# One layer of a hybrid backbone: attention begins after the values, gates, modulation and bias loads stand elsewhere, the halo is on GpSimd

## The chip, the cores and the metric

The kernel runs on all 8 cores of one Trainium2 chip. Every core runs the same program on its own share of the data and none waits for another. The metric is the time of the slowest core, in microseconds (us). Each core has TensorE (matmuls, PE in the profile), VectorE (DVE), ScalarE (ACT), GpSimd (POOL), SyncE (SP) and 16 DMA engines. In this kernel each engine works through its own list of instructions in order, and waits on semaphores.

## What is computed

One layer over two groups of tokens with shared weights: 16 prompts of 256 tokens (with their own modulation vector), and 2 samples of 1024 tokens on a grid, which also attend to 256 cached context tokens.

```python
h = modulate(rmsnorm(x, g_mix_pre), sh1, sc1)          # sh, sc, gt: silu(cond) @ w_mod + b_mod
qa, ka, va, qb, kb, vb = project(h, w_in)
# prompts: full self attention, heads a (8) and b (8 on 2 KV heads, with sinks)
# samples: a = 8x16 neighbourhood with position bias + context,
#          b = +-128 window with rope and sinks + context
x = x + gt1 * rmsnorm(concat(rmsnorm(oa), rmsnorm(ob)) @ w_out, g_mix_post)
h = modulate(rmsnorm(x, g_ffn_pre), sh2, sc2)
u = conv3(h @ w_up)                                    # three taps along the tokens
x = x + gt2 * rmsnorm((silu(u_gate) * u_val) @ w_down, g_ffn_post)
```

The new keys and values of the prompts are outputs too.

## The kernel before

A core has two prompts (512 tokens, 4 row tiles of 128: xP), 256 own sample tokens (xO) with a window of 768 rows around them for keys and values, and two halo rows (xH), the neighbours that the three taps need at both ends. Features stand on the partitions: hT_P and hT_W are the modulated, transposed rows of prompts and window, h2T those of the FFN.

`schedule()` writes one list, SCHED, and all engines walk it: each does its part of a step and skips the rest, so the list is the order of every engine. Steps are tuples. `nq`, `nr`, `nx` are the three parts of a row tile's RMS norm (squares, root, scaling into xn), `tp` and `t2` its transpose. `K`, `kv`, `qa`, `qb`, `V` are the prompts' projections, `KT` transposes of keys. `qk u` and `pv u` are scores and outputs of attention unit u: 0 to 15 are the prompts' 16 head pairs, 16 to 51 the own tokens' units, in eight head pairs of four units (c0, c1 over the context, b1, b2 over the window, for heads b, which come first) or five (c0, c1, u1, u2, u3, for heads a). `fin n` normalises pair n: ScalarE makes the reciprocal of the sums in Rb by a log and an exp, VectorE multiplies into OT, GpSimd squares into sq. `gn` (every four pairs) sums the squares and scales into OTnP or OTnO. `attn(lo, hi)` makes a list of steps: step k has qk of unit k, pv of unit k - 2 and what ends with it. Between them the schedule puts other work: `kaW`, `qaO`, `qbO`, `kbW`, `vbW`, `vx`, `vaW` (projections of the window, the list wp), `wo y hf` (output projection of row tile y, half hf; y is 0 to 3 for prompts, 4 and 5 for own rows, 6 for the halo), `rs` and `res` (root, residual add), and `up 0` to `up 2`, the first FFN products.

The product with w_mod comes in 12 blocks of 512 columns. Blocks 0 to 3 (`cm`) give shift and scale of the first norm, 6 to 9 those of the second, 4 and 5 (`gt 4`, `gt 5`) the first gate, 10 and 11 the second. The late blocks share two buffers, wm0 and wm1: a block's DMA is issued once the block two before it has been used. The gate rows go to DRAM and come back as Gbc, broadcast to all partitions, which the residual path of `wo` needs.

All large loads are issued by GpSimd into one queue and are cast from float32 to bfloat16 on the way: w_mod, the projections, the window's rows, wo, the mask SWM, the biases HB (one load of 580 KB for each head pair of heads a, two buffers HB0 and HB1), the 22 up-weights wu and the down-weights wd. They are issued where GpSimd's walk of SCHED comes to them. HB of pairs 2 and 3 is issued in the branch `fin`, behind two up-weights, after a wait for the last score (u3) of the pair whose buffer it takes. TensorE begins the FFN with `up 0` and then runs 44 products with taps on VectorE.

Lines of the profile that matter: L485 transposes, L493 projections, L545 and L553 w_mod products, L569 and L604 scores, L585 and L590 the matmuls that add HB and SWM, L621 and L650 outputs, L683 gn, L697 wo, L658 the FFN's up product.

## Time and profile before

| | |
|---|---|
| runs of the kernel | 466.93 us median of 3 (466.45 to 468.94) |
| the profiled execution | 462.51 us, its span 461.4 us on core 6 |
| spans of the cores | 455.6 to 461.4 us |
| busy: PE, DVE, ACT, POOL | 361.5, 221.8, 187.3, 117.6 us |
| queue of GpSimd's loads | 43.11 MB, 56.5% of 16 DMA engines' span |
| sizes of one load (as written) | w_mod block 1,024 KB, up-weight 512, down-weight 512, HB 580.5, wo 2,048, SWM 193.5 |

Busy time is the time in which an engine executes. It does not tell which engine sets the end: a wait that a row names does, if the engine is on the path. The granted clock is the share of TensorE's full 2.4 GHz; 0.5 is 1.2 GHz, and a value between is a mixture of the two over the stretch. A row's bracket tells how long the engine was idle just before and what ended it.

### The profile page before, as it was taken

Reading aid. Unit: us, or ns where it says so; the run is one execution under the profiler, and the core shown is the slowest. Engines: PE = TensorE matmul, PEld = TensorE weight load, DVE = VectorE, ACT = ScalarE, POOL = GpSimd, SP = SyncE. Lnnn points to the kernel's source line nnn. Section 1 sums busy time; section 2 is a strip of 40 time slices with the busy share of each in tenths; the row PEclk is TensorE's granted clock in tenths of the full one; section 3 lists DMA queues with packets and bytes.
Section 4 is the critical chain, followed back from the end, with each engine's and each line's share of the span. In section 5 each row is a group of like instructions: output and inputs, shape, how many; then the busy total and the mean of one; then the engine's idle time right before and its main releaser. Section 6 shows DMA issues by size and latency. Waiting matters only on the chain.

```text
span 461.4 us, 7213 instructions; the slowest of 8 cores (455.6 to 461.4 us)
## 1 busy us (share of the span) xinstructions
PE 361.5 (78%) x2556; PEld 191.7 (42%) x2556; DVE 221.8 (48%) x375; ACT 187.3 (41%) x336; POOL 117.6 (25%) x147
## 2 busy tenths in 40 slices
PE   0303997698989777783637795999999999999995
PEld 0202552354654233342213242656555565544442
DVE  1302123556543404672316366697778777732232
ACT  5400132655664352552312245665545545331211
POOL 8100311013743101322011410275554333400000
PEclk9999999789999887998757698999999999999999
DMA  7999999208808994999994009389999300011112
GB/s 170 196 149 174 172 207 316 94 1 167 143 1 119 164 208 88 163 167 168 168 170 80 16 1 193 82 131 154 166 174 186 61 0 1 0 47 45 47 47 91
DMA packets 21915, 54.54 MB, mean 118 GB/s; under 512 B 1770, under 2 KB 3050, under 8 KB 21620
## 3 DMA queue, kind: packets, MB, share of 16 engines
q0 software_dynamic: 16528, 43.11, 56.5%
q1 hardware_dynamic: 5352, 10.97, 7.3%
q8 instruction: 21, 0.34, 0.3%
q14 instruction: 14, 0.11, 0.1%
HBM read 88.26 MB, written 5.78 MB: 204 GB/s over the span
## 4 chain that ended last, share of the span: by engine, by line
PE 59%; DMA 20%; DVE 7%; ACT 5%; issue 5%; POOL 3%; another core or an unknown queue 0%; DVEq 0%; ACTq 0%; POOLq 0%; SPq 0%
PE pp L658 23%; PE pp L728 12%; PE pp L493 11%; DMA wka<-w_a 10%; DMA HB<-nabias 5%; PE pp L697 4%; DMA Gbc<-gscr 2%; DMA wm<-w_mod 2%; PE pp L650 2%; PE pp L485 1%; DMA gscr<-bg 1%; DVE OTnP L1079 1%; PE pp L604 1%; DVE xO L986 1%; DVE xn L942 1%
## 5 line engine op out<-in xcount | busy, mean ns | idle before, releaser
L658 PE MATMUL pp<-h2T,wu 128*128 128x260 bf16 (+1 forms) x704 | 116.9, 328 | 1.8 <-ACT h2T L897 1.8
L658 PEld LDWEIGHTS pp<-h2T,wu 128*128 128x128 bf16 x704 | 68.4, 97 | 48.7 <-issue 3.1
L851 ACT ACTIVATE PT<-pp 128x516 bf16<-128x516 f32 (+5 forms) x52 | 41.7, 812 | 71.1 <-PE pp L604 53.7
L905 ACT ACTIVATE ta<-pp,cst_s 128x772 f32<-128x772 f32 x44 | 43.4, 993 | 45.3 <-PE pp L658 45.3
L1240 POOL TENSOR_TENSOR aT<-ta,ta 128x772 bf16<-128x772 f32 x22 | 40.1, 1823 | 76.4 <-DVE ta L1116 58.1
L728 PE MATMUL pp<-wd,aT 128*128 128x512 bf16 x264 | 57.1, 379 | 0.2 <-POOL aT L1240 0.2
L1113 DVE SCALAR_TENSOR_TENSOR ta<-pp,cst_s,ta 128x771 f32<-128x771 f32 x44 | 44.8, 1019 | 20.1 <-ACT ta L905 20.0
L1116 DVE SCALAR_TENSOR_TENSOR ta<-pp,cst_s,ta 128x771 f32<-128x771 f32 x44 | 44.9, 1021 | 4.6
L1207 POOL TENSOR_TENSOR sq<-OT 128x256 bf16<-128x256 f32 (+1 forms) x24 | 16.7, 697 | 102.2 <-DVE OT L1064 102.2
L728 PEld LDWEIGHTS pp<-wd,aT 128*128 128x128 bf16 x264 | 25.8, 98 | 31.4 <-issue 0.5
L485 PE MATMUL pp<-identb,xn 128*128 128x128 bf16 (+1 forms) x136 | 13.5, 258 | 28.7 <-DVE xn L942 22.0
L1064 DVE TENSOR_TENSOR OT<-pp,Rb 128x256 f32<-128x256 f32 (+1 forms) x24 | 10.1, 423 | 32.6 <-ACT Rb L872 32.6
L816 ACT ACTIVATE fyjunk<-pp 128x512 bf16<-128x512 f32 x12 | 7.1, 597 | 43.2 <-PE pp L728 43.2
L485 PEld LDWEIGHTS pp<-identb,xn 128*128 128x128 bf16 (+1 forms) x136 | 10.3, 117 | 33.6 <-issue 33.5
L545 PE MATMUL pp<-sT,wm 128*128 128x2 bf16 x256 | 7.9, 165 | 19.1 <-DMA wm<-w_mod 17.4
L585 PE MATMUL pp<-HB,identb 128*128 128x452 bf16 (+2 forms) x24 | 7.4, 399 | 18.9 <-DMA HB<-nabias 18.5
L908 ACT ACTIVATE ta<-ta 128x772 f32<-128x772 f32 x22 | 18.5, 839 | 4.1 <-DVE ta L1116 4.0
L975 DVE TENSOR_TENSOR fytmp<-pp,Gbc 128x512 f32<-128x512 f32 x12 | 8.2, 686 | 20.0 <-ACT fyjunk L816 20.0
L697 PE MATMUL pp<-wo,OTnP 128*128 128x512 bf16 x64 | 16.9, 411 | 0.0
L1131 POOL DMA_DIRECT2D wm<-w_mod x12 | 9.1, 764 | 30.3 <-PE pp L545 26.5
L545 PEld LDWEIGHTS pp<-sT,wm 128*128 128x128 bf16 x256 | 7.7, 101 | 20.7 <-issue 20.2
L1140 POOL DMA_DIRECT2D wu<-w_up x22 | 12.6, 577 | 13.7 <-PE pp L697 13.7
(181 smaller groups left out, 504.9 us busy)
## 6 DMA issues: line engine op xcount, KB each, us to landing
wm<-w_mod POOLq DMA_DIRECT2D x12, 1024.0 KB, 17.3
wu<-w_up POOLq DMA_DIRECT2D x22, 512.0 KB, 12.0
wd<-w_down POOLq DMA_DIRECT2D x11, 512.0 KB, 15.8
HB<-nabias POOLq DMA_DIRECT2D x4, 580.5 KB, 15.4
xP<-xp SPq DMA_DIRECT2D x4, 512.0 KB, 9.1
xws<-xw POOLq DMA_DIRECT2D x4, 512.0 KB, 71.1
wo<-w_out POOLq DMA_DIRECT2D x1, 2048.0 KB, 18.2
Gbc<-gscr SPq DMA_DIRECT2D x2, 1024.0 KB, 11.3
```

What stands on the lines that cost most here:

```text
L485: ins = pe.e.transpose(out=psb[b][:, o * 128:o * 128 + p], in_=xn[i % 2][0:p, kc * 128:(kc + 1) * 128], identity=identb[0:p, 0:p])
L493: ins = pe.e.matmul(pb, lhsT=lhsT(kc), rhs=rhs(kc), start=(kc == 0), stop=(kc == 7))
L658: ins = pe.e.matmul(pu[:, lo:hi], lhsT=wu[g % NWU][:, kc, gv, :], rhs=h2T[:, kc, lo:hi], start=(kc == 0), stop=(kc == 7))
L697: ins = pe.e.matmul(ps[BANKS[st][0]][0:p, :], lhsT=o_, rhs=wo[:, c, hf * 512:(hf + 1) * 512], start=(c == 0), stop=(c == 7))
L728: ins = pe.e.matmul(pd[:, hf * 512:(hf + 1) * 512], lhsT=aT[:, g, c0:c0 + 128], rhs=wd[:, g, hf * 512:(hf + 1) * 512], start=(g == 0), sto ...
L851: act.e.activation(out=PT[u % 4][:, :, 0:width], in_=src, func=AF.Exp).then_inc(act_attn.h, act_attn.tick(("exp", u)))
L905: act.e.activation(out=ta[g % 2][gv][:], in_=pp[UP_PP[u % 4]][:, 0:NH2], func=AF.Identity, bias=cbT[:, ch:ch + 1], scale=cwT[:, ch, 1:2]). ...
L908: act.e.activation(out=ta[g % 2][0][:], in_=ta[g % 2][0][:], func=AF.Silu).then_inc(act_ffn.h, act_ffn.tick(("silu", g)))
L1113: dve.e.scalar_tensor_tensor(out=t_[:, 1:NH2], in0=pu[:, 0:NH2 - 1], scalar=cwT[:, ch, 0:1], in1=t_[:, 1:NH2], op0=ALU.mult, op1=ALU.add). ...
L1116: dve.e.scalar_tensor_tensor(out=t_[:, 0:NH2 - 1], in0=pu[:, 1:NH2], scalar=cwT[:, ch, 2:3], in1=t_[:, 0:NH2 - 1], op0=ALU.mult, op1=ALU.a ...
L1207: pool.e.tensor_tensor(out=sq[:, n % 4, 0:w], in0=o_, in1=o_, op=ALU.mult).then_inc(pool_sq.h, pool_sq.tick(n))
L1240: pool.e.tensor_tensor(out=aT[:, g, :], in0=ta[g % 2][0][:], in1=ta[g % 2][1][:], op=ALU.mult).then_inc(pool_a.h, pool_a.tick(g))
```

## The change

1. **Start of the prompts' attention.** It begins right after V. The four `qb` steps (projection of heads b) stand in attention steps 0 to 3, and unit 4 + k waits only for its own `qb`. The norms of the window's six row tiles are spread over the steps: squares of tile 4 + j in step j + 1, root in j + 2, scaling in j + 3, transpose in j + 4. The modulations of hT_W stand at steps 6 and 9; wp begins at step 7.
2. **Gates and modulation.** `gt 4` and `gt 5` stand among the kaW, `cm 6` and `cm 7` among the last projections of that stretch, `cm 8` and `cm 9` at steps 2 and 9 of the own attention (before: cm 6 to 9 at steps 10, 18, 26, 34). The loads of blocks 4 and 5, KT_C and V_C are issued directly behind the window's rows, SWM at the first score; wo only after `qaO 3`, which now comes before qbO.
3. **Biases.** HB0 and HB1 wait for the last prompts' score and not its output. HB of pairs 2 and 3 is issued at the score u3 of pairs 0 and 1, no longer in `fin` behind up-weights. Up-weights go two at a time at pairs 18, 19, 21, 22, 23.
4. **End of the own attention.** `wo` of the prompts begins two steps sooner; `gt 10` and `gt 11` are put around the last t2, ahead of the last `gn`; the FFN's modulation of the prompts (`m2P`) is in two halves, one for each prompt.
5. **Tail and halo.** The steps of wo 6, 4, 5 are written in another order with roots (`rs`) of their own, after both halves of the next tile. The halo's residual add and its norm's scaling go to GpSimd, its squares to ScalarE.
6. **Small loads and stores.** Prompt tiles 1 and 3 are loaded from ScalarE's queue; the stores of the b heads' keys and values follow the last V.

```diff
-            upto = (k - 1) * len(wp) // (len(pa) - 2)
...
+    more = {k: [("qb", k)] for k in range(4)}
+    for j in range(6):
+        for d, x in ((1, ("nq", 4 + j)), (2, ("nr", 4 + j)), (3, ("nx", 4 + j)), (4, ("tp", 4 + j))):
+            more.setdefault(j + d, []).insert(0, x)
+    more[6].append(("mod", 1, 0))
+    more[9].append(("mod", 1, 1))
...
+    s += more[len(oa) - 1] + [("gt", 10)] + more[len(oa) + 1] + [("gt", 11)] + oa[-1] + [("m2P", 1)]
+    s += [("wo", 6, 0), ("wo", 6, 1), ("wo", 4, 0), ("wo", 4, 1), ("rs", 6), ("res", 6), ("wo", 5, 0), ("rs", 4), ("res", 4), ("nq", 14), ("wo", 5, 1)]
+    s += [("nr", 14), ("nx", 14), ("nq", 15), ("rs", 5), ("nr", 15), ("nx", 15), ("up", 0), ("res", 5), ("t2", 6), ("nq", 16), ("nr", 16), ("nx", 16), ("up", 1), ("t2", 4), ("up", 2), ("t2", 5)]
...
+        for jc in (4, 5):
+            pool.wait_ge(pe_cm, ("cm", jc - 2))
+            load_mod(jc)
...
+            elif k == "qk" and st[1] >= NUP and unit_of(st[1])[1:] in ((0, "u3"), (1, "u3")):
+                pool.wait_ge(pe_qk, st[1])
+                load_hb(unit_of(st[1])[1] + 2)
...
-                if n >= NUP + 4 and n < NUP + 6:
-                    i = n - NUP - 4
-                    pool.wait_ge(pe_qk, NUP + UNITS_O.index((i, "u3")))
-                    load_hb(i + 2)
...
+            elif st == ("res", 6):
+
+                pool.wait_ge(l_xh, "in")
+                pool.wait_ge(act_y, ("yrs", 6))
+                pool.wait_ge(dve_y, ("yst", 6))
+                pool.e.tensor_scalar_mul(out=ytmp2[:], in0=ytmp2[:], scalar1=smY[0:2, 2, 3:4]).then_inc(pool_halo.h, pool_halo.tick("t"))
+                pool.wait_ge(pool_halo, "t")
+                pool.e.tensor_tensor(out=xH[:], in0=xH[:], in1=ytmp2[:], op=ALU.add).then_inc(pool_halo.h, pool_halo.tick("x"))
```

**GpSimd, the loads around the later biases.** Before, from the load of w_mod block 9 on (wm1 and wm0 are blocks 9 and 10, wu the up-weights, sq the squares of a pair, HB0 and HB1 the biases of pairs 2 and 3):

```order
L1131 DMA wm1_106<-w_mod 128x4x1024
L1207 TENSOR_TENSOR sq_101<-OT1_96 128x258
L1140 DMA wu4_69<-w_up 128x2048
L1140 DMA wu5_70<-w_up 128x2048
L1137 DMA HB0_134<-nabias 128x2322
L1131 DMA wm0_105<-w_mod 128x4x1024
L1207 TENSOR_TENSOR sq_101<-OT1_96 128x258
L1140 DMA wu6_71<-w_up 128x2048
L1140 DMA wu7_72<-w_up 128x2048
L1137 DMA HB1_135<-nabias 128x2322
```

And of the changed kernel, from the load of block 11 (wm1) on:

```order
L1145 DMA wm1_106<-w_mod 128x4x1024
L1223 TENSOR_TENSOR sq_101<-OT0_95 128x258
L1154 DMA wu0_65<-w_up 128x2048
L1154 DMA wu1_66<-w_up 128x2048
L1223 TENSOR_TENSOR sq_101<-OT0_95 128x258
L1154 DMA wu2_67<-w_up 128x2048
L1154 DMA wu3_68<-w_up 128x2048
L1151 DMA HB0_134<-nabias 128x2322
L1223 TENSOR_TENSOR sq_101<-OT1_96 128x258
L1151 DMA HB1_135<-nabias 128x2322
```

Eight up-weights and block 10 stood ahead of the last bias; now four up-weights do, and the last w_mod block is in front of all of them.

**VectorE, from the first OT of the prompts' attention to the first modulation of hT_W.** Before (OT are a pair's outputs, junk the squares of a norm, xn the scaled rows, hT_W the copy of a transpose and its modulation), the modulation stood ahead of every OT:

```order
L934 SCALAR_TENSOR_TENSOR junk_113,smN_51<-xws3_90 128x1024
L924 COPY hT_W_63<-pp3 128x8x128
L942 TENSOR_SCALAR xn1_112<-xO_54,smN_51 128x1024
L945 TENSOR_SCALAR hT_W_63<-hT_W_63,AB_50 128x384 x8
L1064 TENSOR_TENSOR OT0_95<-pp2,Rb0_102 128x256
L942 TENSOR_SCALAR xn0_111<-xws2_89,smN_51 128x1024
```

And of the changed kernel:

```order
L1076 TENSOR_TENSOR OT0_95<-pp2,Rb1_103 128x256
L955 TENSOR_SCALAR xn0_111<-xO_54,smN_51 128x1024
L1076 TENSOR_TENSOR OT1_96<-pp2,Rb0_102 128x256
L1091 SCALAR_TENSOR_TENSOR OTnP_99<-OT0_95,cst_s_43,rg_104 128x256 x4
L947 SCALAR_TENSOR_TENSOR junk_113,smN_51<-xws3_90 128x1024
L955 TENSOR_SCALAR xn1_112<-xO_54,smN_51 128x1024
L937 COPY hT_W_63<-pp3 128x8x128
L958 TENSOR_SCALAR hT_W_63<-hT_W_63,AB_50 128x384 x8
```

Five OT and the first four OTnP now stand ahead of the modulation that the first kaW reads.

**TensorE, the end of the own attention.** Before, in a row:

```order
L650 MATMUL pp<-PT_94,ones_45 64x258 x2
L683 MATMUL pp<-sq,onesb 128x258 x4
L553 MATMUL pp<-wm_105,sT 2x512 x8
L553 MATMUL pp<-wm_106,sT 2x512 x8
L485 MATMUL pp<-identb,xn_112 128x128 x8
L697 MATMUL pp<-wo,OTnO 2x512 x16
```

And of the changed kernel:

```order
L654 MATMUL pp<-PT_94,ones_45 64x258 x2
L556 MATMUL pp<-wm_105,sT 2x512 x8
L488 MATMUL pp<-identb,xn_112 128x128 x8
L556 MATMUL pp<-wm_106,sT 2x512 x8
L687 MATMUL pp<-sq,onesb 128x258 x4
L701 MATMUL pp<-wo,OTnO 2x512 x16
```

The sum of squares (sq) moved from the front of the gate products (wm) to behind them, directly ahead of the output projection that needs its result.

## Rows read from the trace of the kernel before

**Rows 1.** The page, part 2: 40 equal slices, in tenths.
```profile
PE   0303997698989777783637795999999999999995
DMA  7999999208808994999994009389999300011112
```

**Rows 2.** Windows: stretch, length, busy of PE, PEld, DVE, ACT, POOL, clock, DMA share, GB/s.
```profile
72.14:153.84 81.70, 69.03 (x537) 37.34 (x538) 42.31 (x99) 44.85 (x85) 25.50 (x38) 0.94 0.55 116
153.84:247.40 93.56, 60.48 (x645) 29.80 (x644) 34.92 (x72) 34.78 (x67) 15.29 (x24) 0.82 0.91 153
247.40:261.39 13.99, 7.78 (x29) 2.75 (x28) 6.56 (x11) 3.26 (x8) 6.23 (x5) 0.69 0.46 77
261.39:288.82 27.43, 21.41 (x98) 8.89 (x97) 17.23 (x43) 14.09 (x41) 2.25 (x5) 0.84 0.41 86
288.82:399.00 110.18, 109.97 (x680) 65.97 (x681) 86.55 (x86) 59.46 (x66) 48.55 (x40) 1.00 0.59 99
```

**Rows 3.** Waits, 154 to 262: who waited for whom, in total, times, longest.
```profile
PE pp L585 <- DMA HB<-nabias: 18.5, 2, 10.0
...
PE pp L650 <- DVE OT L1064: 8.9, 5, 5.6
...
DVE ytmp L962 <- DMA Gbc<-gscr: 8.4, 1, 8.4
...
PE pp L590 <- DMA SWM<-swmask: 3.2, 1, 3.2
PE pp L683 <- POOL sq L1207: 3.2, 2, 2.9
```

**Rows 4.** Timeline of GpSimd: start, length, instruction.
```profile
206.87 0.55 POOL L1137 DMA_DIRECT2D HB<-nabias  x1
...
215.67 0.55 POOL L1137 DMA_DIRECT2D HB<-nabias  x1
```

**Rows 5.** Shorter windows, and a DMA issue (KB each, us to landing).
```profile
80.00:100.00 20.00, 14.37 (x101) 7.50 (x102) 12.36 (x25) 13.31 (x26) 1.97 (x2) 0.74 0.18 66
160.00:165.00 5.00, 4.59 (x41) 2.17 (x40) 0.29 (x1) 3.22 (x6) 0.00 (x0) 0.59 1.04 170
185.00:190.00 5.00, 4.02 (x38) 2.02 (x38) 4.38 (x7) 1.99 (x4) 2.08 (x3) 1.00 1.08 175
109.09:153.84 44.75, 41.10 (x353) 23.69 (x354) 22.22 (x57) 25.32 (x47) 19.09 (x29) 1.00 0.67 104
...
wm<-w_mod POOLq DMA_DIRECT2D x12, 1024.0 KB, 17.3
```

**Rows 6.** Timelines of TensorE and ScalarE, 65 to 94.
```profile
65.08 7.07 PE L493 MATMUL pp<-wva,hT_P 128*128 128x512 bf16 x32
...
85.99 0.39 PE L569 MATMUL pp<-QT_P,KT_P 64*128 64x256 bf16 x4 [0.95 <-DVE QT_P L921]
...
93.39 2.67 PE L493 MATMUL pp<-hT_W,wka 128*128 128x384 bf16 x8
...
76.03 1.06 ACT L799 ACTIVATE junk_a<-xws 128x1024 bf16<-128x1024 f32 x1 [3.19 <-DMA xws<-xw]
```

**Rows 7.** Groups by line and shape, 72 to 154: busy us, mean ns, idle before.
```profile
L851 ACT ACTIVATE PT<-pp 128x1024 bf16<-128x1024 f32 x16 | 16.3, 1021 | 13.3 <-PE pp L569 13.2
L872 ACT ACTIVATE Rb<-Rb 128x256 f32<-128x256 f32 x16 | 6.7, 416 | 1.5
...
L1079 DVE SCALAR_TENSOR_TENSOR OTnP<-OT,cst_s,rg 128x256 bf16<-128x256 f32 x16 | 7.5, 530 | 3.1 <-ACT rg L882 3.1
...
L934 DVE SCALAR_TENSOR_TENSOR junk<-xws 128x1024 bf16<-128x1024 f32 x2 | 2.4, 1222 | 2.3 <-DMA xws<-xw 2.3
...
L553 PE MATMUL pp<-wm,sT 128*2 128x512 bf16 x16 | 3.6, 379 | 0.0
```

**Rows 8.** The page's groups by line, and the halo's add in VectorE's timeline.
```profile
L1240 POOL TENSOR_TENSOR aT<-ta,ta 128x772 bf16<-128x772 f32 x22 | 40.1, 1823 | 76.4 <-DVE ta L1116 58.1
...
270.91 0.73 DVE L986 SCALAR_TENSOR_TENSOR xH<-ytmp,smY,xH 2x512 f32<-2x512 f32 x1
```

114 lines of the change are left out of this document (61 added, 53 removed).

## The prediction

> **What bounds the kernel now.** I read the views from coarse to fine. The 40 slices [rows 1] give the three regions: a head in which the DMA engines are full and TensorE waits for weights, a middle, and from slice 26 on a TensorE that is full at its upper clock. The windows [rows 2] put numbers on it. The prompts' stretch (72.14 to 153.84) is 81.70 us with TensorE busy for 69.03. The own tokens' attention (153.84 to 247.40) is 93.56 us with only 60.48 busy and a mean granted clock of 0.82, so busy time itself is stretched there. The handover to the last output projections (247.40 to 261.39) is 13.99 us with 7.78 busy, and the tail of projections, norms and transposes (261.39 to 288.82) is 27.43. The FFN from 288.82 on is TensorE alone (109.97 of 110.18). The change touches nothing in the FFN, so it is worth what it does ahead of 288.82.
>
> The list of waits [rows 3] says what the own attention waits for: 18.5 us in two waits for the position biases HB, 8.9 us (5.6 at once) for a normalised output OT that VectorE had ready late because it stood behind 8.4 us of waiting for the gate rows Gbc, and 3.2 us for SWM. None of these is arithmetic. The biases are late because of where their DMA is issued: HB for pair 2 is issued at 206.87 behind two up-weights, HB for pair 3 at 215.67 behind a w_mod block and two more up-weights [rows 4], all in one queue, which moves some 170 GB/s at a DMA share of 1.04 [rows 5].
>
> **The prompts' stretch: +1 us.** Attention now starts straight after the values. V ends on TensorE at 72.15 (65.08 + 7.07), so the first score falls from 85.99 [rows 6] to about 72.3. I count nothing of those 13.7 us as a gain, since the projections of the own tokens need hT_W, and its norms are now interleaved one per attention step. ScalarE sets that pace. A step costs it an exp of 1.02 and two Rb passes of 0.42 [rows 7], together 1.85. In steps 1 to 6 that is 11.1. Three norm squares at 1.06 and the reading of their sum (3.6, [rows 6]), five pairs of one-column roots (2.5) and three evictions, two of half an exp's width and one of its whole (2.2), are estimates by the nearest shapes and make it 19.4, less some 2.4 because neighbours overlap by about 0.1: 17. The first own row has landed at 76.0 [rows 6] and sits behind all weights now as before, so step 6 leaves ScalarE at about 93.5. VectorE then has, in this order, four OTnP at 0.53, a square of 1.22, the scaling of xn, the copy to hT_W, and the first piece of the modulation [rows 7], as the second piece of the order above shows: 2.1 + 1.2 + 0.75 + 0.7 + 0.35 = 5.1. First kaW at 98.7, where it was 93.39 [rows 6].
>
> From its first kaW to the first own score the kernel before takes 153.84 - 93.39 = 60.4. Now five steps of scores and outputs are already done (5 x 0.9 = 4.5), two transposes too (1.2), and the two modulation blocks cm 6 and 7 come in (2 x 0.8): 56.3, with waits as before. 98.7 + 56.3 = 155.0 against 153.84. Bounds: 93.4 + 56.3 = 149.7 if ScalarE's steps hide the norms after all, and 159 if each ordinary wait grows by half. The gates (3.6 for 16 matmuls, [rows 7]) only move inside this stretch, and what hides them is nothing: they are TensorE time in both.
>
> **The own attention: -33 us.** From 93.56 I take: the HB waits, 18.5; of the 5.6 behind Gbc the part over an ordinary handover of 0.9, 4.7; SWM, 3.2; cm 6 and cm 7, moved out, 1.6. Each of these waits also leaves TensorE at its lower level: after SWM the window 160 to 165 has a clock of 0.59 with 4.59 of 5 us busy [rows 5]. I count about 20 us of working time at the lower level behind the four waits, 8 behind SWM, 5 behind Gbc, 3 and 4 behind the two HB waits, worth half: 10, and take 9. That leaves 56.6. New waits come in: TensorE no longer pauses, so VectorE and ScalarE (34.92 and 34.78 busy in this window, [rows 2]) have 60 us for what they had 94 for. I add 2.5 at the pair ends and 1.5 for cm 9, which stands in TensorE's queue at step 9. Sum 60.6, so the last output is at 215.6.
>
> **Is the queue able to do that?** It must be asked, as the biases are hidden only while it is. A w_mod block of 1,024 KB [rows 5] takes 6.2 us at 170 GB/s, an up-weight of half that 3.1, HB 3.5, wo of twice that 12.4. The two w_mod blocks for the gates, KT_C, V_C and SWM now follow the own rows at once and are in by about 101; the queue then idles till TensorE has used a block. Block 6 goes out at about 110 (gate 4 done), 7 at 124, wo at 130, all in by 148 with Gbc beside them; 8 lands at about 154, the first two HB at 162, 9 at 168, 10 at 175, 11 at 181, four up-weights at 194, HB of pair 2 (issued at its slot's last score, 188) at 198, HB of pair 3 at 201. Wanted: block 8 at 156, block 9 at 168 (the 1.5 above), HB of pair 2 at step 28, 155 + 46 = 201, and of pair 3 at 210. So 3 us of slack on the first bias and 9 on the second. POOL itself is no obstacle: all that stands ahead of HB there is a sum of squares.
>
> One rule speaks against this. Rows first: between 185 and 190 VectorE was busy for 4.38 of 5 us and the DMA share was 1.08 at 175 GB/s [rows 5], so a busy VectorE did not starve the queue. The Trainium skill (SBUF — State Buffer, section "SBUF: two separate sides") says that a DMA issued from GpSimd needs descriptors which GpSimd cannot write while VectorE runs an instruction in a two-port mode. By the row this costs nothing; by that rule each issue could lose up to one VectorE instruction. It would come out as a rival, priced below.
>
> **Handover: -6 us.** Before: last output, a wait for the squares, gn, two gate blocks of which the second waits for its DMA, the norm of the last prompt rows, t2: 13.99. Now both blocks landed long before and gate, t2, gate (1.8 + 0.6 + 1.8, by [rows 7]) cover the 2.9 us to the squares [rows 3]. Then gn 0.6, ScalarE's two passes 1.0, four OTnO 1.7 and 0.3 of handover are bare: 8.0.
>
> **Tail: +1.5 us.** The six output blocks stay at about 13.1. The halo's root now stands behind the squares of wo 4 on ScalarE, 10.6 after the stage's start where it was 7.4. Then GpSimd does what VectorE did: before, two halves of 0.73 for 2 x 1024 [rows 8]. No row shows GpSimd on this shape; a product of two tensors on 128 x 772 takes it 1.82 [rows 8], 2.4 ns a column, so 2.4 for the add over 1024 and between 0.7 (VectorE's own rate) and 2.4 for the scaling, 3.1 to 4.8; I take 3.7, since one input is read and not two. The halo's square moves to ScalarE, and the square of wo 5 and three roots queue behind it. Against this VectorE loses 3.3 us of halo work. Walking it through: transpose 6 at 19.8 after the start (was 14.8), transpose 4 at 23.6 (was 21.2), FFN at 28.9 (was 27.4). From -3, if freeing VectorE is what counts, to +5.
>
> **Head and FFN: 0.** Two of the xP loads go out from ScalarE's queue and the K/V stores of the small heads go out later; the head ends on wka's landing and neither changes the bytes ahead of it by more than the stores, which come after it.
>
> **Sum.** +1 - 33 - 6 + 1.5 = -36.5, from the profiled execution's 462.5 to 426.0. The runs' median is 466.93, 4.4 above the profiled one, so the forecast is **430.5 us**.
>
> **Rivals.**
> 1. The queue stays last. With 3 us of slack, a queue that is 8 us behind (gates later, Gbc dearer) makes HB of pair 2 wait 5 and leaves TensorE at its lower level: +5 to +10, 438. For: the DMA share of 0.91 over the whole stretch [rows 2]. Against: it would idle for some 20 us between 101 and 130.
> 2. The prompts' stretch gains: kaW at 93 to 95, 425.
> 3. The tail is dearer (5.0 for the halo, then ScalarE's queue): +5, 435.
> 4. Ordinary waits vanish together with the long ones: -6, 424.
> 5. The change doesn't do what it says: the wait for HB turns into one for block 8, 9 or HB again, one queue having the same bytes: +18.5, 449. Against: some 70 us of data stood ahead of the last bias after the first gate, and it now has a longer run-up.
> 6. By the skill's rule on two-port modes, the twelve issues between the gates and the last bias would lose up to 1.22 us each, the longest VectorE instruction of [rows 7]: 15 less the slack of 3, 443.
> 7. Slower than before: from 72 to 216 TensorE works in short pieces between ScalarE's steps and sits at its lower level. About 112 us of full-speed work lie there; if more than 36 us of it moves to the lower level, the gain is gone; with two thirds, 75 more, 505. For: the start of the attention before, 80 to 100, has a clock of 0.74. Against: from 109 to 154, with 3.6 us of short waits in it, it was 1.00 [rows 5].
>
> **Chances.** Forecast 0.50, rival 1 0.15, rival 2 0.11, rival 3 0.10, rival 4 0.07, rival 5 0.04, rival 6 0.01, rival 7 0.02. The range from 419 to 446 holds forecast, 1, 2, 3 and 4 with the bounds of their terms (prompts -5 to +4, queue 0 to +10, tail -4 to +4). Half a per cent, 2.3 us, is about what a measurement of this kernel can tell from no change: faster 0.96, same 0.02 (between rivals 5 and 7), slower 0.02.
>
> **What would show it.** First score near 72.3, first kaW near 98.7, first own score near 155; no wait of over 1 us for HB, SWM or Gbc; clock above 0.95 in the own attention; its last output 60 us after its first score; FFN's full products from about 252. A wait for HB in the list refutes the queue's walk, a first own score under 150 or over 160 the prompts' sum, a tail outside 24 to 32 the halo's.

## The result and the profile after

| | before | changed |
|---|---|---|
| runs | 467.14 us median of 4 (466.45 to 468.94) | 449.51 us median of 4 (448.67 to 450.11) |
| the profiled execution, its span | 462.51, 461.4 on core 6 | 448.67, 447.3 on core 0 |

The ratio is 0.9615, with a 95% interval of 0.9583 to 0.9648. The kernel is 17.6 us faster; 36.6 were forecast, to 430.5, and the range ended at 446. In the profiled executions the gain is 13.8 us: the one of before lay 4.6 under its median, the changed one 0.8. Some executions have the cores of one die at a lower clock and are some per cent longer; all medians, ratios and gains here are of executions without that.

The 40 slices of the changed kernel's page, core 0, answer to [rows 1]:

```profile
PE   0401799858786998788785938999999999999994
PEclk9999999968899799989698969999999999999998
DMA  8999999994759999998888078499999000011121
```

TensorE is full from slice 26 on, as before, but of a shorter span. Between slices 9 and 24 it is still 7 or 8 in most places. The windows of the changed kernel, core 0, columns as in [rows 2], cut at its own stage bounds:

```profile
75.00:101.00 26.00, 17.93 (x147) 9.11 (x149) 13.13 (x25) 20.67 (x44) 6.59 (x7) 0.84 1.03 217
101.00:165.75 64.75, 55.01 (x450) 31.71 (x452) 29.98 (x77) 23.53 (x43) 20.97 (x30) 0.90 0.80 128
165.75:231.50 65.75, 53.90 (x573) 27.14 (x580) 37.02 (x79) 34.43 (x67) 12.30 (x19) 0.92 0.92 133
231.50:243.15 11.65, 4.91 (x31) 1.97 (x29) 6.71 (x11) 4.26 (x9) 6.80 (x7) 0.99 1.02 135
243.15:273.68 30.53, 21.19 (x95) 9.21 (x98) 14.34 (x37) 13.86 (x42) 10.19 (x7) 0.78 0.47 87
273.68:384.00 110.32, 109.41 (x668) 66.07 (x682) 86.71 (x86) 59.58 (x66) 48.63 (x40) 1.00 0.61 98
```

The stretch between the first kaW and the first own score has this row in the kernel before, core 6:

```profile
93.39:153.84 60.45, 55.38 (x454) 30.62 (x454) 32.34 (x82) 32.91 (x61) 24.89 (x37) 0.98 0.56 93
```

It became longer, 64.75 for 60.45, although five attention steps had moved out of it. TensorE stands still for 9.7 us in it (64.75 - 55.01) where it was 5.1, and its clock is 0.90 for 0.98, so that less work keeps it busy as long (55.01 for 55.38). The own tokens' attention (third row) fell from 93.56 to 65.75. Of the 27.8 us, 6.6 are busy time and 21.2 are idle time.

The list of waits for the same two stretches of the changed kernel, and for what follows them up to the FFN, core 0:

```profile
PE pp L496 <- DVE rtmp L1064: 3.2, 1, 3.2
PE pp L496 <- DVE hT_W L958: 2.4, 1, 2.4
PE pp L556 <- DVE KT_W L937: 1.9, 1, 1.9
PE pp L496 <- DVE hT_W L937: 1.6, 1, 1.6
...
PE pp L654 <- DVE OT L1076: 9.0, 6, 2.7
...
PE pp L488 <- POOL xn L1253: 7.2, 1, 7.2
PE pp L701 <- DVE OTnO L1091: 4.9, 1, 4.9
```

The first four are in the prompts' stretch. All are waits for VectorE: for the copy and the modulation that make hT_W, for a bank of a kaW's result ahead of the gate (L556), and for rope's first half. In the own attention the waits for HB (18.5) and SWM (3.2) of [rows 3] are gone and none for a transfer has come in (on core 6 there is one of 0.7 for HB); what is left is 9.0 us for the pairs' outputs OT. The last two are the tail's wait for the halo's row and the handover's for the last OTnO.

GpSimd issues the biases of pairs 2 and 3 at these times, against 206.87 and 215.67 in [rows 4], in front of and not behind up-weights:

```profile
200.76 0.53 POOL L1151 DMA_DIRECT2D HB<-nabias  x1 [2.35 <-PE pp L608]
...
211.72 0.59 POOL L1151 DMA_DIRECT2D HB<-nabias  x1 [3.82 <-PE pp L608]
```

The stages, each as the median over the eight cores of one profiled execution, of the difference between first matmuls (for the own attention's end, the last V_W output), in us. This table is also what the experiments are read by. K is the first K projection. The changed kernel stands in it three times, as "changed", a_again and a_third: no stage differs by more than 1.0 between them, and K to first score and "to up 0" differ most.

| kernel | K to first score | to first kaW | to first own score | own attention | to wo 6 | to up 0 | to down |
|---|---|---|---|---|---|---|---|
| before | 34.6 | 7.4 | 59.9 | 92.8 | 14.2 | 12.1 | 124.6 |
| changed | 22.4 | 26.1 | 64.7 | 65.5 | 11.4 | 12.1 | 127.7 |
| e1_start | 33.8 | 7.4 | 63.3 | 65.8 | 11.2 | 12.1 | 127.6 |
| e2_halo | 21.9 | 25.8 | 64.8 | 65.5 | 11.2 | 12.1 | 124.3 |
| e3_gates | 22.1 | 26.2 | 65.1 | 65.5 | 10.1 | 10.5 | 128.7 |
| b1_hb | 35.9 | 7.4 | 60.1 | 78.2 | 19.3 | 12.5 | 124.7 |
| e4_hb | 22.4 | 26.3 | 65.5 | 71.7 | 11.2 | 12.4 | 127.9 |
| f1_gates_last | 22.2 | 26.2 | 60.1 | 85.9 | 11.2 | 13.0 | 127.8 |
| c1_all | 35.1 | 7.3 | 63.2 | 65.7 | 10.1 | 10.5 | 122.7 |
| c2_ends | 35.2 | 7.4 | 63.9 | 60.0 | 10.1 | 11.9 | 122.7 |
| c2_again | 33.5 | 7.4 | 62.9 | 60.0 | 10.1 | 12.0 | 124.2 |
| d1_mix | 22.1 | 19.5 | 62.7 | 57.5 | 10.1 | 12.0 | 124.2 |
| f2_cm_late | 35.5 | 7.4 | 63.1 | 59.5 | 10.1 | 11.8 | 122.7 |
| f3_mix_late | 22.2 | 19.0 | 62.9 | 61.2 | 10.1 | 12.7 | 124.2 |
| a_again | 22.7 | 26.4 | 64.8 | 65.5 | 11.2 | 13.1 | 127.8 |
| a_third | 22.0 | 26.2 | 64.6 | 65.5 | 11.2 | 12.2 | 128.2 |
| e5_xp | 22.0 | 26.4 | 65.7 | 65.6 | 11.2 | 12.7 | 130.3 |

### The profile page after: what moved, and what is told of

Its sections match the earlier page's. It is cut to its first block, busy times and chain, and to the rows that moved or that the text cites. A ratio compares the mean times of both kernels' runs of the same rounds, so it can differ in the third digit from the quotient of the medians.

```text
span 447.3 us, 7190 instructions; the slowest of 8 cores (441.9 to 447.3 us)
## 1 busy us (share of the span) xinstructions
PE 354.2 (79%) x2522; PEld 191.9 (43%) x2556; DVE 222.0 (50%) x377; ACT 186.9 (42%) x340; POOL 127.1 (28%) x150
## 4 chain that ended last, share of the span: by engine, by line
PE 65%; DMA 10%; DVE 7%; issue 6%; ACT 6%; POOL 4%; DVEq 0%; ACTq 0%; another core or an unknown queue 0%; POOLq 0%
PE pp L662 25%; PE pp L732 13%; PE pp L496 13%; DMA wka<-w_a 10%; PE pp L701 5%; PE pp L654 2%; ACT PT L866 1%; PE pp L608 1%; PE pp L488 1%; PE pp L556 1%; PE pp L625 1%; DVE OTnP L1091 1%; PE pp L573 1%; PE pp L589 1%; DVE OT L1076 1%
## 5 line engine op out<-in xcount | busy, mean ns | idle before, releaser
L866 ACT ACTIVATE PT<-pp 128x516 bf16<-128x516 f32 (+5 forms) x52 | 41.6, 811 | 46.7 <-PE pp L608 27.8
L1223 POOL TENSOR_TENSOR sq<-OT 128x256 bf16<-128x256 f32 (+1 forms) x24 | 19.1, 795 | 89.7 <-DVE OT L1076 87.5
L732 PEld LDWEIGHTS pp<-wd,aT 128*128 128x128 bf16 x264 | 25.8, 98 | 31.4 <-issue 0.5
L488 PE MATMUL pp<-identb,xn 128*128 128x128 bf16 (+1 forms) x136 | 13.1, 253 | 32.2 <-DVE xn L955 25.0
L496 PE MATMUL pp<-hT_W,wka 128*128 128x384 bf16 x64 | 14.1, 376 | 4.1 <-DVE hT_W L958 2.4
L701 PE MATMUL pp<-wo,OTnP 128*128 128x512 bf16 x56 | 15.2, 417 | 1.3 <-issue 1.1
L701 PE MATMUL pp<-wo,OTnO 128*128 128x512 bf16 (+1 forms) x47 | 12.1, 419 | 5.1 <-DVE OTnO L1091 4.9
L548 PEld LDWEIGHTS pp<-sT,wm 128*128 128x128 bf16 x256 | 7.4, 100 | 19.5 <-issue 19.2
## 6 DMA issues: line engine op xcount, KB each, us to landing
wu<-w_up POOLq DMA_DIRECT2D x22, 512.0 KB, 10.1
HB<-nabias POOLq DMA_DIRECT2D x4, 580.5 KB, 10.4
```

The costliest lines, as they stand in the source:

```text
L488: ins = pe.e.transpose(out=psb[b][:, o * 128:o * 128 + p], in_=xn[i % 2][0:p, kc * 128:(kc + 1) * 128], identity=identb[0:p, 0:p])
L496: ins = pe.e.matmul(pb, lhsT=lhsT(kc), rhs=rhs(kc), start=(kc == 0), stop=(kc == 7))
L701: ins = pe.e.matmul(ps[BANKS[st][0]][0:p, :], lhsT=o_, rhs=wo[:, c, hf * 512:(hf + 1) * 512], start=(c == 0), stop=(c == 7))
L732: ins = pe.e.matmul(pd[:, hf * 512:(hf + 1) * 512], lhsT=aT[:, g, c0:c0 + 128], rhs=wd[:, g, hf * 512:(hf + 1) * 512], start=(g == 0), sto ...
L866: act.e.activation(out=PT[u % 4][:, :, 0:width], in_=src, func=AF.Exp).then_inc(act_attn.h, act_attn.tick(("exp", u)))
L1223: pool.e.tensor_tensor(out=sq[:, n % 4, 0:w], in0=o_, in1=o_, op=ALU.mult).then_inc(pool_sq.h, pool_sq.tick(n))
```

## The experiments

**The yardstick.** The changed kernel ran again in the second and the third group of runs. The four groups ran on four chips. The kernel before was at 462.25 in the first group (e1, e2, e3 and b1), at 467.41 in the second, 466.7 in the third and 466.6 in the fourth (f1, f2 and f3). The first and the fourth had no run of the changed kernel.

a_again: 

> The changed kernel itself, beside the others of this group on one chip, as the yardstick of them all. Its ratio to the kernel before was 0.9615; 0.958 to 0.965 is what every theory expects.

Measured: 449.23, ratio 0.9615 (0.9588 to 0.9642).

a_third: 

> The changed kernel again, as the yardstick of this group on its chip. The kernel before stood at 462.25 us in the first group and at 467.41 in the second, so that ratios of different groups need one: 0.9615 if the chips differ in a common factor, above 0.965 where the kernel before is the quicker one, if the difference lies in its waits for transfers.

Measured: 450.14, ratio 0.9656 (0.9624 to 0.9689). So ratios of different groups may be 0.4% apart for the same kernel, and its two intervals overlap. For the first and the fourth group I go by stages.

**The start.** The changed kernel with the start of the kernel before:

```diff
-    more = {k: [("qb", k)] for k in range(4)}
...
+    s += [("qb", 0), ("nq", 4), ("nq", 5), ("qb", 1), ("nr", 4), ("nr", 5), ("nx", 4), ("qb", 2), ("nx", 5), ("nq", 6), ("nq", 7), ("tp", 4), ("qb", 3)]
+    rows_in = [[("tp", 5), ("nr", 6), ("nr", 7), ("nx", 6), ("nq", 8), ("nq", 9)], [("tp", 6), ("nx", 7), ("nr", 8), ("mod", 1, 0)],
+               [("tp", 7), ("nx", 8), ("nr", 9)], [("tp", 8), ("nx", 9)], [("tp", 9), ("mod", 1, 1)]]
...
-        if k >= 7:
+        if k >= 2:
...
```

> The changed kernel with the start of the kernel before: four qb projections and the first norms ahead of the prompts' attention, the own rows' norms, transposes and modulation packed into its first five steps, projections from step 2 on; gates, cm 6 and cm 7 stay inside the stretch, everything from the own tokens' attention on stays as changed. Theory A (the stretch lost its time because one norm stage per step and the modulation stand in ScalarE's and VectorE's queues behind the steps' own work): K projections to first kaW fall back from 49.0 us to 42, first kaW to first own score ends at 61 to 62 (59.8 as before, plus 1.6 for the two modulation blocks), together 10 less: 439 to 441. Rival B (the gates and modulation blocks put into the middle are what lengthens the stretch): first kaW to first own score stays at 65 or grows by the 5.7 of scores and transposes that come back into it, and the time stays at 447 to 450.

Measured: 438.26, ratio 0.9481 (0.9458 to 0.9504). The time is not to be held against 449.5, as this group's chip is the quicker one. From K to the first own score it takes 104.5 where the changed kernel takes 113.2, both as sums of the table's medians: 8.7 us less, with the other stages unchanged. Theory A named the stages rightly: kaW 41.2 after K and not 48.5. But the stretch behind it is 63.3, not 61 to 62. Its row in the windows of this kernel, core 7:

```profile
93.50:157.30 63.80, 57.62 (x520) 32.44 (x520) 33.17 (x86) 32.43 (x61) 23.58 (x35) 0.96 0.81 139
```

Six us idle and a clock of 0.96, for 9.7 and 0.90 of the changed kernel: that is what the early start costs inside the stretch. Against the kernel before the stretch is 3.4 longer. The two modulation blocks are 1.6 of it at the forecast's price, and 1.8 are left, which the next experiment looks for. (A block has 0.94 us in TensorE's timeline, which would make it 1.9 and 1.5.)

**The gates in the middle.** The edit moves the two gates behind the last projection and, with them, all four modulation blocks into the own attention (cm 6 and cm 7 leave the stretch).

```diff
-    wp = [("kaW", c, 0) for c in range(4)] + [("gt", 4)] + [("kaW", c, 1) for c in range(4)] + [("gt", 5)] + ...
+    wp = [("kaW", c, 0) for c in range(4)] + [("kaW", c, 1) for c in range(4)] + ...
...
+    wp += [("vaW", t) for t in range(6)] + [("gt", 4), ("gt", 5)]
...
-    more = {2: [("cm", 8)], 9: [("cm", 9)]}
+    more = {2: [("cm", 6)], 6: [("cm", 7)], 11: [("cm", 8)], 19: [("cm", 9)]}
```

> The changed kernel in which the two gates stand behind the last projection of the own rows, as in the kernel before, and all four modulation blocks in the own tokens' attention, at steps 2, 6, 11 and 19. What counts is the stretch from the first kaW to the first own score, 64.7 in the changed kernel. Theory (only the start lengthens it): it loses the 1.6 of the two modulation blocks, 63.1, range 62.5 to 63.8. Rival (the gates between the kaW, with their handover through VectorE, lengthen it too): 61.5 or less. The time as a whole is expected above the changed kernel's, 455 to 465, as the blocks and with them the biases come later in the queue.

Measured: 467.15, ratio 1.000 (0.9976 to 1.0024). The rival holds: the stretch is 60.1, 4.6 shorter, of which the modulation blocks are 1.6 and the gates' place 3.0, by difference. Much of the 3.0 is the clock: five cores take 60.0 to 60.2 at 0.95 or 0.96 and three 61.5 to 62.1 at 0.90 or 0.91, where all of the changed kernel's take 64.5 to 65.3 at 0.90 to 0.92. And with the gates last the whole gain is gone. The own attention is 85.9 for 65.5. Two waits for transfers in it, core 2, and its window:

```profile
PE pp L548 <- DMA wm<-w_mod: 9.0, 1, 9.0
PE pp L589 <- DMA HB<-nabias: 3.0, 1, 3.0
```

```profile
162.50:252.10 89.60, 66.35 (x641) 31.43 (x641) 37.37 (x81) 34.74 (x67) 14.65 (x22) 0.77 0.85 141
```

The load of modulation block 6 is issued once gate 4 is used, in the changed kernel (core 0), then here (core 2):

```profile
112.92 0.82 POOL L1145 DMA_DIRECT2D wm<-w_mod  x1 [4.11 <-PE pp L556]
```

```profile
161.02 0.75 POOL L1145 DMA_DIRECT2D wm<-w_mod  x1 [4.59 <-PE pp L556]
```

It is asked for 48 us later, TensorE waits for it, everything behind it in the queue is later, and the clock is 0.77 for 0.92. So the gates cost up to 3.0 where they stand and are what pays for the change: they start the chain of blocks, each of which is asked for when the one two before it is used. The edit moved cm 6 and cm 7 too, so it does not part the gates from them; but b1_hb below, with the gates as late and the blocks at their old steps 10 to 34, takes 97.5 for own attention and handover together, and this run 97.1, so the blocks' steps seem to matter little once the gates are late (b1_hb has the old order at the end of the attention). The changed kernel takes 76.9. The expectation of the time, 455 to 465, was too low.

**The biases' issue, alone and taken away.** The kernel before with this edit, and the changed kernel without it. Besides the lines shown both move the up-weights as item 3 of the change does: two at a time at pairs 18, 19, 21, 22 and 23, none at pair 20. So it is the issue of the biases together with two up-weights less ahead of it.

```diff
+            elif k == "qk" and st[1] >= NUP and unit_of(st[1])[1:] in ((0, "u3"), (1, "u3")):
+                pool.wait_ge(pe_qk, st[1])
+                load_hb(unit_of(st[1])[1] + 2)
...
-                if n >= NUP + 4 and n < NUP + 6:
-                    i = n - NUP - 4
-                    pool.wait_ge(pe_qk, NUP + UNITS_O.index((i, "u3")))
-                    load_hb(i + 2)
```

b1_hb: 

> The kernel before with one edit: the biases HB of pairs 2 and 3 are issued as soon as TensorE has used their slot's last score, as the change does, not behind the up-weights of the pair's end; gates, modulation, start and tail as before. Theory A (the place of the issue alone is what made the biases late): the two waits of together 18.5 us vanish, less 2 for what waits next, 450 to 452. Rival B (the queue is late as a whole, by the modulation and gate blocks asked for in the middle of the attention): they shrink by one pair of up-weights each, some 6 us together, 460 to 462.

Measured: 453.52, ratio 0.9806 (0.9772 to 0.984), 8.7 us under the 462.25 of its group. The theory's 450 to 452 and the rival's 460 to 462 were both made against 467; as gains they are 15 to 17 and 5 to 7, and the measured 8.7 lies between, nearer to the rival. The own attention alone is 14.6 shorter. Its waits, core 2:

```profile
PE pp L650 <- DVE OT L1064: 10.1, 6, 5.1
PE pp L590 <- DMA SWM<-swmask: 4.7, 1, 4.7
PE pp L585 <- DMA HB<-nabias: 3.4, 1, 3.4
```

One wait of 3.4 is left of 18.5. Then the handover takes 19.3 where it took 14.2: the last gate block, asked for late, is now what comes last there, with 5.3 us (`PE pp L553 <- DMA wm<-w_mod` in the list of the whole span). That is where 5 us of the gain went.

e4_hb, the opposite edit in the changed kernel: 

> The changed kernel in which only the issue of the biases HB for pairs 2 and 3 goes back to the pair's end, behind two up-weights each, as in the kernel before. Theory (the place of the issue is worth its part in the changed kernel too): issued at 209 and 219 where it was 200.8 and 211.7, with two up-weights of 3.1 us each ahead, landing at 219 and 229 where they are wanted at about 217 and 227: waits of 2 to 3 us each and the clock behind them, 5 to 7 more, ratio 0.972 to 0.977. Rival (the gates and modulation blocks out of the queue were enough): no wait, ratio within 0.003 of the changed kernel's.

Measured: 456.07, ratio 0.9755 (0.9729 to 0.9781) beside 0.9615, 6.8 us above the 449.23 of its group. The theory holds, in one piece and not in two. Issues and wait, core 3:

```profile
209.23 0.55 POOL L1151 DMA_DIRECT2D HB<-nabias  x1
...
220.43 0.56 POOL L1151 DMA_DIRECT2D HB<-nabias  x1
```

```profile
PE pp L589 <- DMA HB<-nabias: 7.0, 1, 7.0
```

So the issue's place is worth 8.7 alone and 6.8 beside the rest, the place of gates and blocks 17 to 18 once the issue is moved. Own attention and handover together are 107.0 before, 97.5 with the issue moved alone, 82.9 with all but the issue moved (e4_hb) and 76.9 with everything. Alone the issue gives 9.5 and the rest 24.1, together 30.1: they overlap by 3.5 only. The rest is the gates and blocks for the most part; the new order at the attention's end is in it with some 3, the handover's 14.2 for 11.2.

**The handover.** The sums and products of gate rows 10 and 11 wait for the last OTnO:

```diff
+                pool.wait_ge(dve_attn, ("otn", 5))
                 pool.wait_ge(l_bg[1], "all")
```

> The changed kernel in which GpSimd's sums and products for gate rows 10 and 11 wait until VectorE has written the last OTnO; nothing else moves, and the gate rows are wanted only by the FFN's end. Theory (the four OTnO instructions took 3.5 us in place of 1.7 because GpSimd's four products ran beside them): OTnO is back at 1.7, the last output projections start 1.8 us sooner, 447.5 to 448. Rival (they are long for another reason): OTnO stays at 3.5 and the time at 449.5.

Measured: 446.00, ratio 0.9644 (0.9618 to 0.9671). OTnO as a timeline of VectorE shows it, in the changed kernel (core 0), then here (core 6):

```profile
239.49 3.52 DVE L1091 SCALAR_TENSOR_TENSOR OTnO<-OT,cst_s,rg 128x258 bf16<-128x258 f32 x4 [4.38 <-ACT rg L897]
```

```profile
239.63 1.68 DVE L1091 SCALAR_TENSOR_TENSOR OTnO<-OT,cst_s,rg 128x258 bf16<-128x258 f32 x4 [4.38 <-ACT rg L897]
```

All eight cores have 1.68 here, as in the kernel before, and 2.76 to 4.08 in the changed kernel, four of them 2.76. And GpSimd at the same time in the changed kernel, core 0, then here, core 6:

```profile
238.04 1.25 POOL L1240 TENSOR_TENSOR bg<-graw,bg 2x512 f32<-2x512 f32 x1
239.26 1.25 POOL L1238 TENSOR_TENSOR graw<-graw,bg 2x512 f32<-2x512 f32 x1
240.66 1.26 POOL L1240 TENSOR_TENSOR bg<-graw,bg 2x512 f32<-2x512 f32 x1
```

```profile
241.58 1.37 POOL L1239 TENSOR_TENSOR graw<-graw,bg 2x512 f32<-2x512 f32 x1 [5.68 <-DVE OTnO L1091]
```

The same four instructions take 1.68 us when GpSimd is idle and 3.52 beside its products, which read and write two rows of 2 KB only. The cause is shown. By the Trainium skill (SBUF — State Buffer, section "Who interferes with whom") a VectorE instruction with two inputs in SBUF contends with a GpSimd instruction that reads SBUF; OTnO has two, OT and rg, and the trace agrees. TensorE's wait for OTnO is 3.1 on all eight cores, where the changed kernel has 4.2 to 5.5; the stage is 1.3 shorter, the next 1.6. That the time shows it is not shown: 0.9644 lies among the changed kernel's own 0.9615 and 0.9656, and the tail behind it gave 1.0 back.

**The halo.** Back on VectorE, its square stays on ScalarE:

```diff
             elif k == "nx":
-                if st[1] != 14:
-                    norm_scale(st[1])
+                norm_scale(st[1])
...
             elif k == "res":
-                if st[1] != 6:
-                    post_add(st[1], ytmp[st[1] % 2])
+                post_add(st[1], ytmp2 if st[1] == 6 else ytmp[st[1] % 2])
```

> The changed kernel with the halo's residual and its norm's scaling back on VectorE (its square stays on ScalarE, the order of work stays). GpSimd took 2.84, 2.35 and 2.84 us for what VectorE does in two halves of 0.73 and one scaling. Theory (the halo on GpSimd is on the path of the tail): TensorE's wait of 7.2 us ahead of the halo's transposes falls by 3 to 4, the FFN starts 3 us sooner, 446 to 447. Rival (VectorE's queue, with the gates of the output projections in it, is the tail's limit, and GpSimd only relieved it): the wait moves to the transposes of the last own rows, 449 to 451.

Measured: 443.43, ratio 0.9583 (0.9557 to 0.9608). The last stage is 124.3 for 127.7, as long as before the change: 3.4 us. The ratio alone would not show it, as its interval meets those of the changed kernel. GpSimd in the changed kernel's tail, core 0:

```profile
253.48 2.84 POOL L1246 TENSOR_SCALAR ytmp<-ytmp,smY 2x1024 f32<-2x1024 f32 x1 [11.56 <-ACT smY L841]
256.48 2.35 POOL L1248 TENSOR_TENSOR xH<-xH,ytmp 2x1024 f32<-2x1024 f32 x1
258.77 2.21 POOL L1154 DMA_DIRECT2D wu<-w_up  x4
261.35 2.84 POOL L1253 TENSOR_SCALAR xn<-xH,smN 2x1024 bf16<-2x1024 f32 x1 [0.36 <-ACT smN L821]
```

The same rows on VectorE here, core 2:

```profile
251.21 1.39 DVE L993 SCALAR_TENSOR_TENSOR xH<-ytmp,smY,xH 2x512 f32<-2x512 f32 x2
...
255.12 0.73 DVE L949 TENSOR_SCALAR xn<-xH,smN 2x1024 bf16<-2x1024 f32 x1
```

5.35 us from start to end against 1.39, and 2.84 against 0.73. The wait of 7.2 for the halo's row is gone; in the list from the own attention's end to the FFN, core 2, this is what stands for it:

```profile
PE pp L485 <- DVE xn L949: 3.0, 2, 1.8
PE pp L485 <- DVE h2T L1108: 2.6, 2, 1.9
```

**The head.** K projections began at 51.4 in the changed kernel's profile and at 49.3 before.

```diff
-        for t in (0, 2):
+        for t in range(4):
             load_x(xP[:, t, :], ...)
```

> The changed kernel in which all four blocks of the prompts' rows are asked for by SyncE again, as in the kernel before, and none by ScalarE. Theory (the second issuer is what moved the K projections' start from 49.3 to 51.3): K projections start 2 us sooner than in the yardstick, time 2 less. Rival (that start goes with the chip and the execution): the same start within 0.7 us and the same time.

Measured: 450.75, ratio 0.9665 (0.9634 to 0.9696). K begins at 50.4 and in the yardstick at 50.0. The rival holds; the 2 us are no part of the change.

**All three together.**

> The start of the kernel before, the halo's residual and scaling on VectorE, and the gate rows' products behind the last OTnO, all three in the changed kernel. If they add up: 6.2 for the start, 2 to 3.5 for the halo, 1.1 for the OTnO, 9 to 11 less than the changed kernel, ratio 0.938 to 0.942. If the halo's gain and the OTnO's are taken back by a wait behind them, as the time of the OTnO's run suggests, it stays at the start's own 0.948.

Measured: 434.33, ratio 0.9299 (0.9274 to 0.9324) beside 0.9615, 14.9 us less than the 449.23 of its group. By stages from K to the FFN's down products it takes 314.6 where the changed kernel takes 329.9 and the three alone 321.2, 325.6 and 328.2: gains of 8.7, 4.3 and 1.7, sum 14.7, measured 15.3. They add up. My 9 to 11 was too low because I took the ratios of the first group against 0.9615 of another.

**The pairs' ends.** The waits for OT in the own attention stood, in the timeline, one step behind the output projection that could have covered them. Six halves of wo are moved, by one or two steps, so that seven of the eight stand between a pair's last output and the next one's first (one stood there already):

```diff
+    ENDS = ((5, 9), (13, 17), (20, 22), (27, 32))
     for y in range(4):
         k = 4 + 8 * y
-        for d, x in ((0, [("wo", y, 0)]), (4, [("wo", y, 1)]), ...
+        for d, x in ((ENDS[y][0] - k, [("wo", y, 0)]), (ENDS[y][1] - k, [("wo", y, 1)]), ...
```

> The same combination, in which seven of the eight output projection halves inside the own tokens' attention stand between a pair's last values and the next pair's first, where they stood one step earlier or later; nothing else moves. TensorE waited 9.0 us in six pieces there for the pair's normalised output OT. Theory (these waits are bare, and each has a lower clock behind it): the 1.8 us of a half covers all but a remnant, the own attention is 6 to 9 shorter, ratio 0.920 to 0.928. Rival (VectorE's queue sets the pace there, and the half's gate behind OT delays it by as much): the waits move behind the half, gain under 2, ratio 0.935 or more.

Measured: 431.59, ratio 0.9240 (0.9205 to 0.9274); again in the third group, 431.12 and 0.9240 (0.9212 to 0.9268). The waits for OT fell from 8.7 to 0.2 or none, the stage from 65.7 to 60.0, 5.7 where 6 to 9 were forecast. But the cores part: in the one profiled execution of the third group four take 62.3 to 62.7 and four 55.3 to 57.7. The windows of this stage there, core 5 and core 4:

```profile
156.00:218.70 62.70, 54.81 (x577) 27.09 (x576) 36.67 (x79) 34.69 (x67) 11.96 (x19) 0.92 0.91 147
```

```profile
153.70:209.00 55.30, 49.70 (x572) 26.14 (x579) 36.90 (x79) 34.69 (x67) 11.91 (x19) 1.00 0.98 160
```

And the wait for modulation block 9 in it, core 5, then core 4:

```profile
PE pp L546 <- DMA wm<-w_mod: 4.1, 1, 4.1
```

```profile
PE pp L546 <- DMA wm<-w_mod: 0.5, 1, 0.5
```

The same work takes 54.81 busy at 0.92 and 49.70 at 1.00. Against the 65.7 without the edit the one gains 3.0 and the other 10.4, and the time is that of the slowest core.

**Block 9.** In this kernel cm 8 and cm 9 stand at steps 4 and 15:

```diff
-    more = {2: [("cm", 8)], 9: [("cm", 9)]}
+    more = {4: [("cm", 8)], 15: [("cm", 9)]}
```

> The combination with output projections at the pairs' ends, with modulation blocks 8 and 9 two and six steps later (4 and 15 for 2 and 9). On the slow cores of the combination TensorE waited 4.1 us for block 9 and the own attention took 62.7, with 0.92 granted; on the fast ones 0.5 and 55.0, with 1.00. Theory (that wait, on a queue with no slack left, makes the difference between cores): all cores at 55 to 57, slowest core 4 to 6 shorter, 425 to 427, ratio 0.910 to 0.916. Rival (the block wanted later pushes blocks 10 and 11 and the biases later, and another wait for a transfer takes its place): 430 to 434.

Measured: 431.25, ratio 0.9225 (0.9189 to 0.9261). The rival holds. The block is there, and the bias behind it is not, core 6:

```profile
PE pp L587 <- DMA HB<-nabias: 6.0, 1, 6.0
```

All eight cores wait for it, 3.4 to 6.9 us, and none for block 9. With the pairs' ends covered the queue has no slack: what is asked for later lands later.

**A mixed start.** Attention behind V as in the changed kernel, norms close together as before it, modulation behind step 4, projections from step 5:

```diff
+    mix = [[("qb", 0), ("nq", 4), ("qb", 1)], [("nq", 5), ("nr", 4), ("nx", 4), ("qb", 2)],
+           [("tp", 4), ("nr", 5), ("nx", 5), ("nq", 6), ("qb", 3)], [("tp", 5), ("nr", 6), ("nx", 6), ("nq", 7)],
+           [("tp", 6), ("nr", 7), ("nx", 7), ("mod", 1, 0), ("nq", 8)], [("tp", 7), ("nr", 8), ("nx", 8), ("nq", 9)],
+           [("tp", 8), ("nr", 9), ("nx", 9)], [("tp", 9), ("mod", 1, 1)]]
```

> The last combination with a mixed start: the attention begins straight after the values, as in the changed kernel, but the own rows' norms come close together, so that the first modulation stands behind step 4 and not behind step 6, and the projections from step 5 on. Theory (ScalarE's and VectorE's queues set the first kaW by what stands ahead of them): two attention steps of 1.85 less are ahead of it, first kaW at about 93 to 95 with five steps done where the combination has it at 93.2 with two, so first own score 3 to 5 sooner, 426 to 429. Rival (all these orders share one bound, the landing of the own rows and the total work of ScalarE and VectorE up to the modulation): first kaW at 97 or later, first own score unchanged within 1.5, 430 to 433.

Measured: 428.93, from three executions only, ratio 0.9197 (0.9152 to 0.9243) beside 0.9240 (0.9212 to 0.9268): not told apart. The first kaW stands at 91.5, where c2_again has it at 90.8 and the expectation counted from 93.2; and the first own score is where it was, 153.8 in both: the stretch between is 62.7 although three steps more are already done. Neither side is right: the kaW moved as the theory has it, the end as the rival has it. With late blocks as well:

> The same late blocks in the kernel with the mixed start, whose stages ended 1.3 us sooner at the own attention's end, on eight cores' median, but whose time was the combination's. Theory: the wait for the block hid the difference, 423 to 426. Rival (the mixed start gives back in the FFN and in lower clocks what it gains): the same as the run without the mix, within 1 us.

Measured: 432.10, ratio 0.9241 (0.9208 to 0.9275). The rival's number. The four versions with the pairs' ends covered (c2_ends, d1_mix, f2_cm_late, f3_mix_late) lie between 429 and 432 and cannot be told apart; the changed kernel is at 449.5 and the one before at 467.

## Why the prediction was wrong

In the profiled execution 426.0 were forecast and 448.67 came, 22.7 more. Core 6 of before against core 0 of the changed kernel, by first matmuls:

| term | forecast | measured | miss |
|---|---|---|---|
| head, K at | 50.1 | 52.6 | 2.5 |
| K to first score | 22.2 | 22.3 | 0.1 |
| K to first kaW | 48.6 | 48.4 | -0.2 |
| first kaW to first own score | 56.3 | 64.7 | 8.4 |
| own attention | 60.6 | 65.4 | 4.8 |
| handover | 8.0 | 12.0 | 4.0 |
| tail, wo 6 to FFN's full products | 28.9 | 30.5 | 1.6 |
| FFN and rest | 172.6 | 173.6 | 1.0 |

(The first score lies within the time to the first kaW; the other lines sum to 22.1.) The median was forecast from this with the distance of before, 4.4, and came with 0.8, which takes 3.6 back. One profiled execution that lies 1% under its median is a bad base for adding. Nine runs of the kernel before on the first group's chip were all between 461.4 and 463.9, so the distance may be the chip's and not the execution's; which chip the profile of before came from is not on record.

**The step that failed** is "56.3, with waits as before". The walk through ScalarE's and VectorE's lists up to the first kaW was right to 0.2 us, and not by luck: ScalarE's step 6 was forecast to end at 93.5, which with the 2.5 of the head is 96.0, and the rg that the four OTnP wait for was done at 95.98. The walk was then given up and the waits of the kernel before were taken over for an order that had put gates, two modulation blocks and a second modulation of hT_W into it. The runs show 64.7 to be made of these: the forecast's 1.6 for two blocks, 3.0 for the gates' place, which I had written down as "only move inside this stretch" (f1_gates_last), and 5.9 that are left for the early start with one norm stage per step (the stretch is 60.1 in that run, with five steps and two transposes, 5.7, less in it than the 59.9 of before). The last two are differences of medians and hold both waits and the lower clock; the 0.5 by which these exceed the miss is the difference between core 6 and the median before. The bound of 159 for the first own score was for waits half as long again; they were nearly twice as long, with the clock at 0.90. So the sign of this part was wrong too: the stretch was to be 4.1 shorter than before (56.3 for 60.4) and came 4.3 longer. I gave the attention's early start no gain, and e1_start shows that it costs 8.7: nothing is had from a first score 11 us earlier when the projections behind it begin 7 later and stand denser.

**Own attention.** Mechanism right: no wait for HB, SWM or Gbc, the queue's walk held, none of its blocks was late, and both halves of it were shown to count (b1_hb, e4_hb, f1_gates_last). The own attention began 10.8 us later than forecast, which gave the queue more time than its walk had; but in e1_start it begins at 153.9, and there the only waits for a transfer are of 1.0 and 0.4, on two cores. The sizes were off in two places. Idle time fell by 21.2 where 22.4 were forecast. Of busy time 10.6 should have gone, 9 by the clock; it was 6.6, and the clock stayed at 0.92 where I wanted over 0.95. The cause of both is the term "I add 2.5 at the pair ends": the waits for OT were 9.0 in six pieces, while in [rows 3] the four besides that of 5.6 had been 3.3 in all. The combination without them takes 60.0, and 55.3 on a core at full clock.

**Handover.** Order and covers came as forecast, and the terms for ScalarE and gn held; the term "four OTnO 1.7" was 3.5 on core 0 (2.8 to 4.1 over the cores), as GpSimd's gate products ran beside it. Work put early is not free if it runs beside the instruction on the path and slows it. The other 2 us stand in the list of waits of this stage, core 0:

```profile
PE pp L488 <- DVE xn L955: 1.8, 1, 1.8
```

The last t2 between the two gates waited for its row, so that the cover ended 6.1 us after the last output and not 4.2; the squares had been ready by then.

**Tail.** Mis-sized: scaling plus add were 5.35 from start to end, not 3.7, and the later scaling of xn 2.84, not the VectorE rate. "Between 0.7 and 2.4 for the scaling" had its upper bound at a product of two inputs; one input took longer. The stage's end moved by 3.1, not 1.5, and putting it back gains 3.4.

**Rivals.** None of the seven was it. Rival 3 (tail dearer) happened in part: the halo took its 5.0 and more, 5.35, but the tail was 1.6 over the forecast and not 5. Of rival 2 the opposite happened. Rival 5's time, 449, came for another reason: the waits for transfers did vanish. Rival 1 is seen only in the faster versions (c2_ends, f2_cm_late). Rival 6 cannot be seen: VectorE was busy for 37 of 66 us of the own attention, and on core 0 no wait for a transfer came of it. The rule behind it is the Trainium skill's (SBUF — State Buffer, section "SBUF: two separate sides"); no run here shows it at work. The range was too narrow: all its terms' misses above 0.2 have one sign, as each was computed from work alone and what surrounds it was taken to stay.

**Not settled.** Why TensorE's clock is lower wherever the attention begins early. With the mixed start it explains that the stretch does not shrink: core 5 of d1_mix needs 58.22 us of busy time for 485 recorded matmuls at 0.91, core 3 of c2_again 57.65 for 521 at 0.96, and TensorE stands still for some 6 us in both. What brings the clock down was not tried alone. Nor was how the 1.8 in e1_start and the 3.0 in f1_gates_last, both called the gates' place, share between the clock, the bank that L556 waits for and VectorE's two operations on the gate's row.

## What to carry to other kernels

When loads of one queue are each asked for after the use of an earlier one, find the first link and move that: here the two gates at the head of it, with the blocks behind them, were worth 17 to 18 us, and a better place for two biases alone 8.7. When long waits are taken out of a stage, sum the short ones that remain with the clock behind them, and put the independent work exactly between the producer and the consumer of each, not a step beside it: six halves of wo moved by one or two steps took 5.7 us out of a stage. And a step that is packed into another engine's cadence must be walked through to the end of its stretch; taking over the waits of the old order failed by 8 us.
